# Squares of a core's own tokens from a second load of their rows, for the first norm's rstd

### What is the reference?

```python
hn = rms_norm(h, norm_gain[i])                 # h: 16 meta tokens, then 2048 tokens; 2048 features
proj = hn @ w_in[i]                            # 2048 x 4352
q, k, v, g_attn, u_pool, g_pool = jnp.split(proj, splits, axis=-1)
q, k = rope(q), rope(k)                        # 16 query heads, 2 key/value heads of 64
a = swa_sink_attention(q, k, v, attn_sinks[i])
p = multiscale_pool(u_pool, pool_w[i], pool_scale[i])
mix = jnp.concatenate([a * jax.nn.silu(g_attn), p * jax.nn.silu(g_pool)], axis=-1)
h = h + mix @ w_out[i]
out = rms_norm(h, final_norm_gain)
# rms_norm: r = rsqrt(mean(x * x) + 1e-5);  x * r * g
```

### What does the change do?

- ScalarE no longer squares `xt` in steps 6 to 13, and POOL no longer adds these squares (seven adds less; the three halo adds stay). PE no longer sums them; only the halo part (`halo_sums`, 8 small passes) is left after unit 16.
- SP loads the own tokens' rows again, token-major, 1 MB for each of the two tiles of 128 tokens, into the space of `xt`: one behind the load of unit 18, one behind that of unit 19, each with a wait for `x_lo` = 16 ahead of it.
- ACT squares each tile of rows (128 x 2048, with `accum_out`, so the sum of a token comes out in the same instruction) in step 16, behind the halving of unit 19. `keys_moved` goes from step 16 to step 17, behind the halving of unit 20. `queries_high(0)` goes from step 18 to 19 (behind `rstd_row`), `queries_low(0)` on DVE from 19 to 20.
- DVE scales in two instructions, the second behind the squares.
- PSUM: the first rope table goes to bank 4 instead of 1, the values to banks 7 and 5 instead of 4 and 1. The values' transposes now wait for all four query copies; unit 22 no longer waits for the values' low halves.

```diff
-TABLE_BANKS = (1, 6)
+TABLE_BANKS = (4, 6)
-SQUARES_AT = [6 + i for i in range(KT // 2)]
+OWN_AT = (KV_UNITS * 4 + 2, KV_UNITS * 4 + 3)      # 18, 19
+SQUARES_AT = AT_Q1 + 2                             # 16
-KEYS_AT = AT_Q1 + 2
+KEYS_AT = AT_Q1 + 3
+X_SUMS = HALO_STEPS - 1
...
@@ sync
+                if n in OWN_AT:
+                    sp.wait_ge(x_lo, KT)
+                    t = OWN_AT.index(n)
+                    sp.dma_start(x_rows[:, t, :], x_own[t]).then_inc(own_in, 16)
@@ gpsimd
-            for done, (rows, i) in enumerate(SUM_ORDER):
...
+            for i in range(1, HALO_STEPS):
+                if i > 1:
+                    pool.wait_ge(x_sums, i - 1)
+                pool.wait_ge(halo_sq, i + 1)
+                first = halo_t[:, 0:HALO_STEP, :] if i == 1 else halo_sum[:]
+                nc.gpsimd.tensor_tensor(halo_sum[:], first, halo_t[:, ts(i, HALO_STEP), :], ALU.add).then_inc(x_sums, 1)
@@ scalar
-            def squares(i):
...
+            def own_squares(t):
+                act.wait_ge(own_in, 16 * (t + 1))
+                here = x_rows[:, t, :]
+                nc.scalar.activation(here, here, ACT.Square, accum_out=own_sq[:, t:t + 1]).then_inc(own_done, 1)
...
-                if n in SQUARES_AT:
-                    squares(SQUARES_AT.index(n))
+                if n == SQUARES_AT:
+                    for t in range(TILES):
+                        own_squares(t)
-                if n == RSTD_AT + 2:
+                if n == RSTD_ROW_AT + 1:
                     queries_high(0)
@@ vector
-                tsc(nrm[:, 0, :], ps[:, 6, 0:2 * (1 + TILES)]...[:, :, 0], 1.0 / D, EPS, ...).then_inc(x_ms, 1)
+                tsc(nrm[:, 0, 0:1], ps[:, 6, 0:1], 1.0 / D, EPS, ALU.mult, ALU.add).then_inc(x_ms, 1)
+                dve.wait_ge(own_done, TILES)
+                tsc(nrm[:, 0, 1:1 + TILES], own_sq[:], 1.0 / D, EPS, ALU.mult, ALU.add).then_inc(x_ms, 1)
@@ tensor
-                if i == 0 and m == 1:
-                    pe.wait_ge(v_lo, 2)
...
-                for t in range(TILES):
-                    for s in range(2):
-                        last = mm(ps[:, 6, ts(1 + t, 2)], sq_sum[:, s, ts(t, P)], ones[:, 0:2], ...)
...
+                pe.wait_ge(q_evac, 2 * TILES)          # in values(), which writes banks 7 and 5
```

More of the change, by code:

```diff
@@ L188 @@
 POOLED_HIGH_AT = [POOLED_AT[j] if j < 4 else max(POOLED_AT[j], PW_AT[0] + 1) for j in range(U_TILES)]
-SUM_ORDER = (("own", 1), ("halo", 1), ("own", 2), ("own", 3), ("own", 4), ("halo", 2), ("own", 5), ("own", 6),
-             ("own", 7), ("halo", 3))
-X_SUMS = len(SUM_ORDER)
+X_SUMS = HALO_STEPS - 1
 H_AT = [UNITS // 4 + 4 * i for i in range(2 * TILES)]
@@ L245, in build @@
         region = ExitStack()
-        sq = sb("sq", [P, 2, TOK], where=region)
-        sq_sum = sb("sq_sum", [P, 2, TOK], where=region)
+        wide = sb("wide", [P, 1 + TILES, P], where=region)
         halo_sum = sb("halo_sum", [P, HALO_STEP, HALO], where=region)
@@ L447, in _ @@
                 nc.gpsimd.memset(z[:].bitcast(F32), 0.0).then_inc(zeroed, 1)
[L449 to L461 removed]
+            for i in range(1, HALO_STEPS):
[4 more added lines that the diff above has]
+                nc.gpsimd.tensor_tensor(halo_sum[:], first, halo_t[:, ts(i, HALO_STEP), :], ALU.add).then_inc(x_sums, 1)
             pool.wait_ge(zeroed, 1)
[L463 removed]
+            pool.wait_ge(x_ms, 2)
             nc.gpsimd.tensor_tensor(nrm[:, 1, :], nrm[:, 0, :], half_c[:], ALU.pow).then_inc(rstd_ready, 1)
             pool.wait_ge(rstd_ready, 1)
[L466 removed]
+            nc.gpsimd.tensor_copy(wide[:], nrm[:, 1, :].unsqueeze(2).broadcast_to([P, 1 + TILES, P])
                                   ).then_inc(rstd_wide, 1)
@@ L567, in halo_squares @@
                 nc.scalar.activation(here, here, ACT.Square).then_inc(halo_sq, 1)
-            def squares(i):
-                act.wait_ge(x_lo, 2 * i + 2)
-                here = xt[:, 2 * i:2 * i + 2, :]
-                nc.scalar.activation(here, here, ACT.Square).then_inc(x_sq_act, 1)
+            def own_squares(t):
+                act.wait_ge(own_in, 16 * (t + 1))
+                here = x_rows[:, t, :]
+                nc.scalar.activation(here, here, ACT.Square, accum_out=own_sq[:, t:t + 1]).then_inc(own_done, 1)
             def group_done(n, t, earlier):
@@ L620, in values_high @@
                 act.wait_ge(v_tp, 1)
[L621 removed]
+                copy(v_blocks(v_h[:]), ps[:, 7, :].rearrange("p (w v d) -> p w v d", w=WINDOWS, v=KVH)
                      ).then_inc(v_hi, 1)
                 for r in (0, 32):
[L624 removed]
+                    copy(meta_v(vm, r), heads(ps[0:META, 5, 0:KVH * DH], KVH)).then_inc(v_hi, 1)
             def keys_high():
@@ L1217, in sums_of_squares @@
                 for s in range(HALO_STEP):
-                    mm(ps[:, 6, 0:2], halo_sum[:, s, :], ones[:, 0:2], start=s == 0, stop=s == HALO_STEP - 1)
-                for t in range(TILES):
-                    for s in range(2):
-                        last = mm(ps[:, 6, ts(1 + t, 2)], sq_sum[:, s, ts(t, P)], ones[:, 0:2], start=s == 0, stop=s == 1)
+                    last = mm(ps[:, 6, 0:2], halo_sum[:, s, :], ones[:, 0:2], start=s == 0, stop=s == HALO_STEP - 1)
                 last.then_inc(x_sums, 1)
@@ L1335, in between @@
                     for t in range(1 + TILES):
-                        last = tp(ps[:, 6, ts(t, P)], rstd_b[:, t, :], ident[:])
+                        last = tp(ps[:, 6, ts(t, P)], wide[:, t, :], ident[:])
                     last.then_inc(rstd_tp, 1)
```

45 lines of the change are left out of this document (14 added, 31 removed).

### What does the profiler show before the change?

The page is one execution under the profiler, slowest core; times in us unless marked ns, Lnnn a source line. Parts: engine busy times, 40 slices in busy tenths (PEclk is TensorE's granted clock), DMA queues, the critical chain, the costliest instruction groups (busy, mean ns, idle before and its releaser), DMA issues.

```text
span 335.4 us, 5050 instructions; the slowest of 8 cores (332.4 to 335.4 us)
## 1 busy us (share of the span) xinstructions
PE 322.5 (96%) x1926; PEld 286.4 (85%) x1926; DVE 238.8 (71%) x333; ACT 187.1 (56%) x339; POOL 61.1 (18%) x62
## 2 busy tenths in 40 slices
PE   7999979999999999999999999999999999999990
PEld 5888858888889899999999989888888888888990
DVE  1777999658999797784796859987965476465411
ACT  4678974662763867454727475854653564445312
POOL 4000793400000020311284302000000030110300
PEclk9999999999999999999999999999999999999997
DMA  7999887063658665453343534758677657754044
GB/s 195 285 332 347 275 235 240 0 193 122 160 198 240 213 192 193 139 176 126 127 146 129 169 125 133 215 154 280 212 202 232 212 180 252 236 189 140 2 125 125
DMA packets 20056, 62.42 MB, mean 186 GB/s; under 512 B 2752, under 2 KB 3520, under 8 KB 19904
## 3 DMA queue, kind: packets, MB, share of 16 engines
q1 hardware_dynamic: 19888, 62.10, 59.5%
q10 hardware_dynamic: 144, 0.01, 0.0%
HBM read 60.00 MB, written 2.10 MB: 185 GB/s over the span
## 4 chain that ended last, share of the span: by engine, by line
PE 86%; DVE 5%; issue 3%; DMA 2%; ACT 1%; SPq 0%; ACTq 0%; POOLq 0%; POOL 0%; DVEq 0%
PE ps L1188 18%; PE ps L1087 15%; PE ps L1089 15%; PE ps L1088 15%; PE ps L1189 9%; DVE wl L791 2%; DMA raw<-in_weights 2%; DVE act L796 1%; PE ps L1150 1%; PE ps L1151 1%; PE ps L1292 1%; PE ps L1303 1%; PE ps L1305 1%; PE ps L1176 1%; PE ps L1291 1%
## 5 line engine op out<-in xcount | busy, mean ns | idle before, releaser
L791 DVE TENSOR_TENSOR wl<-raw,wh 128x1024 fp32r<-128x1024 f32 x71 | 93.9, 1330 | 37.1 <-ACT wh L535 36.9
L535 ACT ACTIVATE wh<-raw 128x1024 fp32r<-128x1024 f32 (+1 forms) x77 | 78.2, 1025 | 49.4 <-DMA raw<-in_weights 28.9
L1188 PE MATMUL ps<-act,wh 128*128 128x512 f32 x256 | 90.7, 397 | 0.0
L1189 PE MATMUL ps<-act,wl 128*128 128x256 f32 x256 | 72.0, 281 | 0.0
L1188 PEld LDWEIGHTS ps<-act,wh 128*128 128x128 f32 x256 | 48.1, 188 | 10.7 <-issue 0.2
L1189 PEld LDWEIGHTS ps<-act,wl 128*128 128x128 f32 x256 | 48.3, 189 | 0.0
L1087 PE MATMUL ps<-act,wl 128*128 128x258 f32 (+3 forms) x128 | 36.8, 288 | 0.0
L1089 PE MATMUL ps<-act,wh 128*128 128x258 f32 (+3 forms) x128 | 36.5, 285 | 0.0
L1088 PE MATMUL ps<-act,wh 128*128 128x258 f32 (+3 forms) x128 | 36.3, 284 | 0.0
L791 DVE TENSOR_TENSOR xw_l<-raw,xw_h 128x1024 fp32r<-128x1024 f32 x16 | 19.6, 1225 | 14.6 <-ACT xw_h L535 14.3
L535 ACT ACTIVATE xw_h<-raw 128x1024 fp32r<-128x1024 f32 x16 | 17.0, 1061 | 17.4 <-DMA raw<-in_weights 17.4
(11 more groups left out here) (183 smaller groups left out, 637.7 us busy)
## 6 DMA issues: line engine op xcount, KB each, us to landing
raw<-in_weights SPq DMA_DIRECT2D x87, 512.0 KB, 4.4
h<-in_weights SPq DMA_DIRECT2D x11, 512.0 KB, 12.3
h<-in_x_own SPq DMA_DIRECT2D x4, 512.0 KB, 5.8
out<-h SPq DMA_DIRECT2D x8, 256.0 KB, 3.9
raw<-in_weights SPq DMA_DIRECT2D x6, 256.0 KB, 5.8
xt<-in_x_t SPq DMA_DIRECT2D x6, 256.0 KB, 14.8
halo_t<-in_x_halo_t SPq DMA_DIRECT2D x4, 256.0 KB, 14.1
fg<-in_fgain SPq DMA_DIRECT2D x1, 1024.0 KB, 8.3
```

Source lines behind the costliest of these rows:

```text
L535: return nc.scalar.activation(dst, src, ACT.Copy, scale=scale)
L791: tt(split_slot(n, wl, xw_l), raw_buf(n), split_slot(n, wh, xw_h).bitcast(F32), ALU.subtract).then_inc(w_low, 1)
L1188: mm(ps[:, bank, :], w_h, act[:, k, :, NEAR:COLS], start=k == 0, stop=False)
L1189: return mm(ps[:, bank, 0:TOK], w_l, act_h[:, k, NEAR:COLS], start=False, stop=k == KT - 1)
```

### What were the times without the change?

| | us |
|---|---|
| median of 3 runs | 337.73 (337.70 to 339.99) |
| the profiled execution, whole | 337.21 |
| its slowest core (core 0), first to last instruction | 335.4 |
| its other cores | 332.4 to 334.8 |
| busy on core 0: PE / DVE / ACT / POOL | 322.5 / 238.8 / 187.1 / 61.1 |
| TensorE's granted clock, mean of a core | 0.990 to 0.993 |

### Faster or slower?

The edit hardly moved the run time (-0.47%).

| | before | after |
|---|---|---|
| median, us (19 runs each, side by side) | 338.23 (336.98 to 339.99) | 336.58 (335.62 to 338.85) |
| ratio | | 0.9953 [0.9939, 0.9966] |
| the profiled execution, whole | 337.21 | 336.46 |
| its slowest core | 335.4 (core 0) | 334.7 (core 2) |

The account below looks back on a forecast made before the run. PE, never idle from 63 to 300 us, sets the time. Core 0 loses 2.1 + 0.9 + 0.1 to 332.3; core 6 loses 1.0 to 333.8, becoming slowest: gain 1.6, median 336.1 us; overall range 334.2 to 338.0.

Parts of the forecast that it names:

- likeliest case: Whole kernel: the forecast itself, median 336.1 us, a gain of 1.6 us, own range 335.3 to 337, chance 0.56.
- The wait for unit 13: PE on core 0 waits for DVE's low half, slowed by POOL's adds; the wait goes whole, -2.1 us.
- Nothing on the other cores: Unit 13's low half: removing PE's 2.1 us wait helps core 0 only; the other seven gain nothing from it.
- PE's sums: After unit 16: PE's own-token passes (L1221) go, -0.9 us on every core; the halo passes stay with 0.8.
- all of it: Rival: core 0's wait is the rule in timed runs, so all terms reach the slowest core; median 334.6, chance 0.22.
- I cost the loads at nothing: SP's two row loads behind units 18 and 19: 2 MB more on a full queue, counted as 0 us.
- that at 56.2: SP's second row tile lands at 56.2 us, 3.2 us behind unit 19's load, at 329 GB/s.
- After 46 us its share falls to 0.68: DMA queue behind 46 us: share falls to 0.68, leaving spare room; the argument against late rows.
- 5.9 us of room: Second row tile, 56.2 to 62.1 us: delay possible before PE loses anything; 3.8 if loads do not move forward.
- rival of late rows: Second tile lands after 62.1 us and PE waits after unit 18; eats the gain 0.08, over 1% slower 0.04.
- The squares: ACT behind unit 19's halving: two 128 x 2048 squares, 1.95 us each, 4.1 us together, ending at 63.0.
- From the squares to PE: DVE's start to POOL's copy end takes 2.6 us; r spread at 65.7, PE wants it at 66.9, margin 1.2.

Follow-up runs that it names:

- e2: Kernel before without POOL's seven own adds, PE summing xt's first two steps instead; 350.49 us against 357.42 for before, at a lower, differing clock.
- e10: Changed kernel with PE's eight small passes put back, POOL's adds still away, at full clock; 336.39 us, ratio to before 0.9964.
- e9: Changed kernel with both POOL's seven adds and PE's eight small passes put back, at full clock; 337.18 us, ratio to before 0.9999.
- e1: Kernel before without PE's eight passes for the own tokens, POOL's adds kept; 355.60 us against 357.42 for before, at a lower clock.
- e8: Changed kernel with POOL's seven adds put back on tiles nobody reads, PE's passes still away; 367.34 us against 368.89 for before, lower clock.
- e7: Changed kernel with 1.5 MB more loaded ahead of the row tiles; 361.82 us against 360.60 for the unaltered changed kernel, lower clock.
- a0: The changed kernel itself, unaltered, run again at a lower clock; 360.60 us against 360.99 for before.
- e6: Changed kernel with the two row loads issued two units later; 360.79 us against 360.60 for the unaltered changed kernel, lower clock.

### Why the prediction held, and where its steps did not

**The size.** I forecast -1.6 us, or -0.5%; measured were -1.65 and 0.5%, and 336.58 lies in the likeliest case's own range (335.3 to 337). The sum was built on one execution, whose slowest core was slowest because of a wait that one core in eight has. It came out right, but not by the shares that I gave it, and that it did so to 0.05 us is luck: before's own median was 338.23 in this group and 337.74 in another.

**The wait for unit 13.** Right in place and mechanism: `halo_low` at 0.93, L789 at 1.22, no wait on any core. e2 and e10 (adds away: 0.93, no wait) and e9 (adds back: 3.01, waits of 1.0 and 1.1 us) show that POOL's adds were its cause. One row was read wrongly: L791 of 45.92 us lay not beside the halo add of 44.30, which ends at 45.69, but beside the next own adds on POOL's timeline of core 0 in before:

```profile
45.77 5.82 POOL L456 TENSOR_TENSOR sq_sum<-sq_sum,xt 128x512 f32<-128x512 f32 x3
```

The 1.1 us that I took from it as the price of a halo add was thus that of an own add; the halo add of the result's profile cost 1.04, so nothing hung on it. The rule of the Trainium skill, SBUF — State Buffer, on contention, that a VectorE instruction with two SBUF inputs and a GpSimd instruction that reads SBUF shut each other out, agrees in kind with those rows. What a group loses there is about 1.05 us or twice that (0.93 to 1.96 and 3.01), beside adds of 1.3 to 2.3 us.

**"Nothing on the other cores"** is the step that failed. In the profile that I had, it was true, but the sum for the slowest core was then built on core 0 alone. In e9's profile two cores have the wait, 2 and 7, and other ones than in before's; at the lower clock, in e1's and e8's, none has it. Adds put back weigh 0.9 +- 0.3 us on the slowest core and 0.3 +- 0.1 on the mean one. The mean fits the forecast (2.1 us on one core of eight is 0.26); the slowest core gets more of it, as a wait of 1 to 2 us makes a core the slowest of its execution, which is what both profiles with the wait show: core 0 in before's, core 7 in e9's. That the wait moves between cores from one execution to the next of the same kernel is my reading of single executions of different kernels, not shown. In my sum the adds were worth 0.7 of the slowest core's 1.6 (what was left once the other cores, 0.9 faster by the passes, became the bound).

**PE's sums, -0.9 on every core.** Right by the rows: 0.89 us are gone on all eight cores, between the halo's sums and the transposes of r. By the times it is not settled at full clock (e10 to after: 0.6 us off the mean core, 0.2 the other way on the slowest, across two groups of runs that differ by 0.5 for the same kernel); at the lower clock it is about 1.0 on the mean core. Some of it may be given back behind the transposes: four cores of after lose 0.3 to 1.2 us there, one each of e9 and e10, none of before, in one execution each. Core spans differ by 2.4 to 3.9 us within one execution, through what comes ahead of the halo's sums (a range of 1.5 to 2.8 us) and through the 7.7 to 9.8 us behind the last product, more than through anything here.

**The rival "all of it"** (334.6) did not come. Core 0 did lose 3.4 us, near the 3.1 that its terms say, but another core took its place, as in the forecast. Not core 6, as I named it, but core 2, and only partly for a late start: 0.8 us of its 2.7 us behind core 0 had come by the halo's sums. Core 6's 334.8 of before, which I had put down to its start, was a start 0.5 us behind the mean core (59.34 against 58.82) and a long end besides (9.2 us behind its last product).

**The loads.** "I cost the loads at nothing" held on seven cores, on the time of e9 within its 0.2%, and unit 14 is not later for them. It did not hold on core 2, where the rows' lateness ends in 0.7 us of PE's waits for `mixed`, by a path that the prediction did not follow. The term behind it, "that at 56.2", was read off core 0 and stood for eight. On core 0 it was 1.1 us short (57.3), on the other six that did not wait 0.5 to 3.4 (56.7 to 59.6). On core 2 it was 4.9 us short (61.1): its queue was behind by the load of unit 18 (52.0 against 48.7) and slower than the 329 GB/s that I divided by. "After 46 us its share falls to 0.68" described a queue that had 2 MB less to carry, and on the one core that stood still: on core 2 of before the share is 0.93 from 46 to 50 us and 0.89 from 50 to 54. Of the 5.9 us of room ahead of the transposes 1.5 to 4.0 were left on seven cores (from the landing to the second square, and the 1.55 behind) and 0.25 on core 2. The rival of late rows deserved more than its 0.12: e7, with 1.5 MB more in front, makes ACT wait on seven cores and PE on two, and that at a clock that leaves the rows some 4 us more.

**The squares.** 1.90 us each where I had 1.95, and ACT's next work begins 3.79 us after their start (58.85 to 62.64) where I had 4.1, as a square and the reading before it overlap by 0.1. The Trainium skill, ScalarE: Activation LUTs, in What ACT_TABLE_LOAD costs, gives 186 ns + 0.833 ns a column, 1.89 us: the trace agrees with it better than with my slope.

**From the squares to PE.** 2.7 us forecast; on core 7 r is spread 62.64 + 2.67 = 65.31. The margin of 1.2 us was 1.55. What moved on ACT behind the squares cost nothing on the cores whose rows were in time: no PE wait for a half of weights, the keys, the tables or the values.

### What carries over to other kernels?

- Read the waits of all cores, and ask of each whether it belongs to that core or only came there this time. A wait of one core in eight can be worth more on the time than on the mean core: removing this one took 0.9 us off the slowest and 0.3 off the mean.
- Split each core's span at points that all cores pass, and compare the parts. Here one part was the same to 0.03 us on 26 of 32 cores, and the waits summed over a span had put the blame on another part.
- Follow a late start past the wait that it was feared for. On core 2 it passed that one with 0.25 us to spare and cost 0.7 us 17 and 30 us later, over ACT, the issue of the next loads and DVE.
- Size the landing of a load on every core, not on one: the second tile landed between 56.7 and 61.1 us in one execution, where one core's rows had given 56.2. Spare share behind the stretch is no cover once the new bytes fill it.
- A gain of 0.5% was told from nothing by 19 runs a side, and 0.4% by 12 against 22 (e10); at a lower clock that moves from run to run it is not to be seen in the median (0.1% on a0). Span times clock is no way around it unless the clocks are equal.
- An experiment at a lower clock answers another question where PE's pace sets the room: the rows of e6 and e7 had some 4 us more than those of the kernel at full clock.

### What was not expected of the hardware?

- The granted clock of the same program: 0.99 on all eight cores in two groups of runs, 0.88 to 0.94 in two others and 0.85 on one die in a fifth, with times of 337, 357 to 361 and 369 us. Two of these groups, half an hour apart, carry the same chip number: 0.88 to 0.94 in the first, 0.99 in the second.
- It moved with the kernel as well: e2, which differs from before by seven adds less on POOL and by the values of r, was granted up to 0.948 and took 350.5 us where its neighbours on the chip took 355.6 to 358.4.
- POOL's power and copy changed places: 0.87 and 1.29 us in after, 1.72 and 0.51 in before on core 0. From DVE's start to the copy's end it was about 2.6 us both times.
